# Set-up of the segment-sum matrices on GpSimd: one lump behind tile 7, or pieces behind tiles 1, 2, 3, 6 and 8

**Profile.** How to read it: one execution, slowest core, us unless ns; L and a number is a source line. 1 busy time by engine, 2 the same in 40 slices (tenths; PEclk the granted TensorE clock), 3 DMA queues, 4 the chain that set the end, 5 groups by cost and what they waited for, 6 DMA issues and landing times.

```text
span 1210.9 us, 22925 instructions; the slowest of 8 cores (1203.9 to 1210.9 us)
## 1 busy us (share of the span) xinstructions
PE 1112.3 (92%) x7263; PEld 567.0 (47%) x7394; DVE 651.6 (54%) x1115; ACT 472.6 (39%) x850; POOL 449.1 (37%) x599
## 2 busy tenths in 40 slices
PE   1799998899999799799999999999999999999994
PEld 0445556355555455344444454444444444444441
DVE  1467666579999675222223555345454545363557
ACT  3476564578888554122222434111111111112143
POOL 2402901445655464133222222333333333333253
PEclk9999999999999899889999999999999999999998
DMA  8992011202123560095503604342516161625034
GB/s 202 200 197 60 36 43 33 47 20 46 38 46 64 90 94 10 17 131 62 152 31 105 156 1 77 81 70 54 104 38 137 40 135 41 134 45 96 19 123 165
DMA packets 89520, 98.12 MB, mean 81 GB/s; under 512 B 10601, under 2 KB 69481, under 8 KB 89372
## 3 DMA queue, kind: packets, MB, share of 16 engines
q0 software_dynamic: 40144, 38.31, 22.8%
q1 hardware_dynamic: 49260, 58.33, 15.7%
HBM read 111.93 MB, written 24.63 MB: 113 GB/s over the span
## 4 chain that ended last, share of the span: by engine, by line
PE 54%; issue 1%; DVE 1%; ACT 1%; POOL 0%; POOLq 0%; DVEq 0%; ACTq 0%
PE bank L2307 19%; PE bank L2343 18%; PE bank L2286 4%; PE bank L2249 3%; PE bank L2257 3%; PE bank L2261 3%; PE bank L2253 2%; PE bank L2365 1%; DVE arena L2514 1%; PE bank L2332 1%; PE bank L2273 1%; ACT arena L2399 0%; DVE arena L2531 0%; ACT arena L2431 0%; DVE arena L2476 0%
## 5 line engine op out<-in xcount | busy, mean ns | idle before, releaser
L2307 PE MATMUL bank<-arena 128*128 128x512 bf16 (+1 forms) x1256 | 233.0, 342 | 2.9 <-ACT arena L2399 1.6
L2343 PE MATMUL bank<-arena 128*128 128x512 bf16 x998 | 223.9, 380 | 6.5 <-DVE arena L2514 4.1
L2574 POOL TENSOR_TENSOR arena<-arena 128x512 bf16<-128x512 bf16 x128 | 134.5, 1053 | 220.4 <-ACT arena L2411 220.4
L2411 ACT ACTIVATE arena<-bank 128x512 bf16<-128x512 f32 (+1 forms) x136 | 79.5, 584 | 349.7 <-PE bank L2307 346.7
L2514 DVE TENSOR_TENSOR arena<-arena,bank 128x512 f32<-128x512 f32 x256 | 174.4, 687 | 66.4 <-PE bank L2343 64.1
L2307 PEld LDWEIGHTS bank<-arena 128*128 128x128 bf16 x1280 | 107.7, 98 | 121.2 <-issue 2.0
L2343 PEld LDWEIGHTS bank<-arena 128*128 128x128 bf16 x1024 | 97.6, 98 | 122.7 <-issue 6.9
L2531 DVE SCALAR_TENSOR_TENSOR arena<-arena,bank 128x128 f32<-128x128 f32 x128 | 35.9, 343 | 150.1 <-PE bank L2365 150.1
L1289 PE MATMUL bank<-arena 128*128 128x512 bf16 x369 | 90.8, 385 | 2.3 <-PEq L411 1.5
L2588 POOL TENSOR_TENSOR arena<-arena 128x512 bf16<-128x512 f32 (+1 forms) x29 | 28.9, 1003 | 100.0 <-DVE arena L2453 75.5
L535 PE MATMUL bank<-arena 128*128 128x512 bf16 (+1 forms) x264 | 62.6, 387 | 3.2 <-DMA arena<-w_in 2.2
(11 more groups left out here) (255 smaller groups left out, 1764.9 us busy)
## 6 DMA issues: line engine op xcount, KB each, us to landing
arena<-xin SPq DMA_DIRECT2D x32, 512.0 KB, 9.4
arena<-w_up POOLq DMA_DIRECT2D x8, 1024.0 KB, 13.1
arena<-w_down POOLq DMA_DIRECT2D x8, 1024.0 KB, 18.5
arena<-sssm SPq DMA_DIRECT2D x16, 512.0 KB, 5.7
nss<-arena SPq DMA_DIRECT2D x16, 512.0 KB, 3.6
yout<-arena SPq DMA_DIRECT2D x16, 512.0 KB, 2.6
gzd<-arena SPq DMA_DIRECT2D x16, 256.0 KB, 2.2
arena<-ssmt POOLq DMA_DIRECT2D x16, 256.0 KB, 3.7
```

The costliest lines, as they stand in the source:

```text
L2307: i = e.matmul(banks[6 + m % 2][:, o:o + n], lhsT=wup[p % 2][:, kc, f * 128:(f + 1) * 128], rhs=hT[:, kc, c0:c0 + n], start=(kc == 0), sto ...
L2343: i = e.matmul(banks[down_bank[m]][:, :], lhsT=upT[k % 2][:, f, j0:j0 + 128], rhs=wdn[p % 2][:, f, half * 512:(half + 1) * 512], start=(f ...
L2411: e.activation(out=rl[m % 2][:, 0:c], in_=banks[6 + m % 2][:, 0:c], func=AF.Relu).then_inc(*rl_set.up(k, w))
L2574: i = e.tensor_tensor(out=upT[k % 2][:, w, 0:n], in0=r[:, 0:n], in1=r[:, 0:n], op=ALU.mult)
```

**Timings so far.**

| | us |
|---|---|
| median of 3 runs (lowest) | 1213.55 (1212.98) |
| the profiled execution, its own time | 1212.42 |
| its span on the slowest core (all cores) | 1210.9 (1203.9 to 1210.9) |
| busy: TensorE, VectorE, ScalarE, GpSimd | 1112.3, 651.6, 472.6, 449.1 |
| chain that ended last: share of TensorE | 54% |
| L1289, matmuls of the tiles' projections, x369 | 90.8 busy |
| L1299, matmuls of the tiles' convolution, x190 | 50.5 busy, 5.7 idle before, released by L1521 (5.5) |

**Task.**

```python
def _causal_conv(xbc, prev, w, bias):
    L = xbc.shape[1]
    xp = jnp.concatenate([prev, xbc], axis=1)
    y = xp[:, 0:L] * w[0]
    for i in range(1, CONV_W):
        y = y + xp[:, i:i + L] * w[i]
    return jax.nn.silu(y + bias), xp[:, -(CONV_W - 1):]

def _segsum_exp(a_cs):
    T = a_cs.shape[-1]
    diff = a_cs[..., :, None] - a_cs[..., None, :]
    mask = jnp.tril(jnp.ones((T, T), dtype=bool))
    return jnp.exp(jnp.where(mask, diff, -jnp.inf))

# in _ssd, for chunks of 128 tokens, 16 heads:
a_cs = jnp.cumsum((dt * a).reshape(b, nc, T, G, HG).transpose(0, 1, 3, 4, 2), axis=-1)
wmat = cb[:, :, :, None] * _segsum_exp(a_cs)
y_diag = jnp.einsum("bcghls,bcsghp->bclghp", wmat, x)
```

**Patch.** The instructions of the block `n == 7` are divided among `n` of 1, 2, 3, 6 and 8. One clearing and one identity copy of `acs2` come behind tile 1 and the other pair behind tile 2; the short rows behind tile 3; the mask values into `md` behind tile 6; the clearing of `hst_bf` behind tile 8. `mask_set` "prompt" is raised by the copy into `md`, now the last of them that chunk 0 needs. Signals and waits are otherwise the same, and so is every instruction's size.

```diff
-                        if n == 7:
-                            pool.wait_ge(zeroed, "md")
-                            e.tensor_copy(out=heads(md[0:64], 16), in_=NEG[0:64].unsqueeze(1).to_broadcast([64, 16, 128]))
+                        if n in (1, 2):
+                            half = n - 1
+                            cols = acs2[half][0:64, 0:2048].rearrange("p (c l) -> p c l", l=128)
+                            e.memset(acs2[half][0:64, :], 0.0).then_inc(*mask_zero.up(half))
+                            pool.wait_ge(mask_zero, half)
+                            e.tensor_copy(out=cols[:, :, 64 * half:64 * half + 64], in_=idb[0:64, 0:64].unsqueeze(1).to_broadcast([64, 16, 64])).then_inc(*mask_zero.up("id", half))
+                        if n == 3:
                             for half in range(2):
                                 cols = acs2[half][0:64, 0:2048].rearrange("p (c l) -> p c l", l=128)
-                                e.memset(acs2[half][0:64, :], 0.0).then_inc(*mask_zero.up(half))
-                                pool.wait_ge(mask_zero, half)
-                                e.tensor_copy(out=cols[:, :, 64 * half:64 * half + 64], in_=idb[0:64, 0:64].unsqueeze(1).to_broadcast([64, 16, 64])).then_inc(*mask_zero.up("id", half))
                                 pool.wait_ge(mask_zero, "id", half)
-                                i = e.memset(cols[0:1, :, 64 * half:64 * half + 1], 0.0)
+                                e.memset(cols[0:1, :, 64 * half:64 * half + 1], 0.0)
                             e.memset(acs2[0][0:64, 0:2048].rearrange("p (c l) -> p c l", l=128)[0:1, :, 64:128], 1.0)
-                            e.tensor_copy(out=acs2[0][0:64, 2048:2112], in_=idb[0:64, 0:64]).then_inc(*mask_set.up("prompt"))
+                            e.tensor_copy(out=acs2[0][0:64, 2048:2112], in_=idb[0:64, 0:64])
+                        if n == 6:
+                            pool.wait_ge(zeroed, "md")
+                            e.tensor_copy(out=heads(md[0:64], 16), in_=NEG[0:64].unsqueeze(1).to_broadcast([64, 16, 128])).then_inc(*mask_set.up("prompt"))
+                        if n == 8:
                             pool.wait_ge(ac_lo, 4)
                             e.memset(hst_bf, 0.0).then_inc(*zeroed.up("hst_bf"))
```

**Forecast.** TensorE was taken to set the pace in the second phase's opening. The terms 4.5 + 1.9 + 0.9 - 0.5 = 6.8 us, taken as 6.5, gave 1207 us, 0.5% faster; range 1203 to 1211.5 us.

**Outcome.** New time over old: 0.9957, so close to no change.

| | before | after |
|---|---|---|
| median of 9 runs, us | 1212.98 | 1208.44 |
| ratio, 95% interval | | 0.9957 [0.9943, 0.9971] |
| the profiled execution, its own time | 1212.42 | 1205.73 |
| its span on the slowest core (all cores) | 1210.9 (1203.9 to 1210.9) | 1204.2 (1198.7 to 1204.2) |
| mean span of the eight cores | 1207.0 | 1201.8 |

The change makes the kernel 0.43% faster, 5.2 us by the ratio, with an interval of 3.5 to 6.9 us. That is well within 2%. The medians include disturbed runs; the ratio leaves them out.

What follows compares the result with a forecast made beforehand.

Steps and rivals of the forecast that it cites:

- TensorE waits for the eviction and the eviction for GpSimd's copy, 4.5 us on the path: At tile 10, ScalarE's eviction waits for GpSimd's late copy and TensorE for the eviction: 4.52 us idle, to be saved.
- At full clock the work behind the wait would take 2.8 us less: Behind tile 10's wait, TensorE runs 3.7 us at clock 0.50 and 6.0 us at 0.85; full clock saves 1.9 and 0.9 us.
- The held adds on VectorE cost 0.5 us: At tiles 1, 2, 3 and 6 GpSimd's pieces hold VectorE's adds 1 to 1.5 us each; counted as 0.5 us lost.
- The pieces fall into GpSimd's idle time: Behind tiles 1, 2, 3 and 6 the moved work lies where GpSimd waits; next copies 1.7 us late (tile 2), 1 us (tile 6).
- Nearly all of it reaches the end: Chunks behind the opening are bound by TensorE, so of the 6.8 us sum 6.5 us should reach the kernel's end.
- The strongest way to the other side: Held VectorE adds reach TensorE through ScalarE's next activation, 4 x 1.3 us; the clock falls there instead: 1214 us or slightly more.

**Why the prediction was right, and which terms were off.**

Measured was 0.43% less time, 5.2 us by the ratio (3.5 to 6.9). The prediction said 6.5 us less, 1207 us, counted from 1213.55 us; the median was 1208.44 against 1212.98. The main cause is that GpSimd's 10.2 us of set-up no longer stand between two tiles' copies at a place where TensorE soon needs them. GpSimd saves the last columns of tile 8 in time, ScalarE evicts tile 10 in time, and TensorE's wait of 4.52 us ahead of tile 10's convolution is gone, with the low clock that followed it. The opening of the second phase shows it: from the first running-sum matmul (L1484) to the first difference matmul (L1314) a core took 42.99 us before and 36.55 us after. This distance is called the stretch below.

- **"TensorE waits for the eviction and the eviction for GpSimd's copy, 4.5 us on the path": right.** With that lump 2.3 us shorter at the same place the wait was 2.24 us. With its instructions divided over tiles 7 to 10, so that the tile copies get in between, the wait was 0.26 us, the stretch 37.2 us and the kernel 0.48% faster than before (0.32 to 0.63%).
- **"At full clock the work behind the wait would take 2.8 us less": right in kind, but it was 1.8 us.** From the start of tile 10's convolution to the first difference matmul TensorE took 4.7 us before on six cores and 3.8 us on two, whose clock came back sooner, and 2.7 us after: 2.0 and 1.1 us, 1.8 us on average. With the lump in place and TensorE kept busy by 20 additional matmuls the clock stayed at 1.00 and the stretch was 1.7 us shorter than before. The prediction read one of the six cores, and counted all the lost clock of stretches that reach to 252 us, 5 us past that matmul, as delay. On that core TensorE took 5.47 us from the start of tile 10's convolution to chunk 0's first projection before, most of it at 0.50, and 3.12 us after, 2.4 us less. As 5.47 is less than twice 3.12, a part of this work was not paced by the clock; which part was not tried. The Trainium skill, "TensorE: Matmul & The Clock Gate", section "What's actually happening", has this clock at half rate after idling and at full rate when busy; the rows agree, with 0.50 (1.2 GHz) and 1.00 (2.4 GHz).
- **"The held adds on VectorE cost 0.5 us": there, but free.** VectorE's bf16 add, 0.29 us when alone, took 1.36, 0.95 and 1.75 us beside the pieces behind tiles 1, 2 and 6; behind tile 3, where the prediction had a fourth, it took 0.28 us. Behind tile 6 the hold moves one tanh of ScalarE by 0.5 us, and TensorE does not see it: apart from an offset of 0.3 us its matmuls start at the same times before and after, from 211 us to tile 10. When the hold of 3.1 us was kept and only the lump divided, the stretch was 37.2 us, so VectorE's hold was no part of the loss. This term and the one above erred in opposite directions. That their sum, 6.8 us, came near the 6.4 us of the stretch is in part luck.
- **"The pieces fall into GpSimd's idle time": right where it counts.** Even 7.2 us in one lump behind tile 1 left 2.90 us of waiting there and gave a stretch of 36.6 us. The piece behind tile 2 made the next copies late, by 1.4 us where 1.7 us was forecast, and TensorE did not wait for them. Behind tile 6 the idle times that the prediction put at about 0.9 and 1.4 us were 0.77 and 1.44 us, and the next copy came 1.0 us late, as forecast.
- **"Nearly all of it reaches the end": right within what can be seen.** The eight cores' mean span fell by 5.1 us where the stretch gave 6.4. Of the difference, 0.5 us is that the cores reached the opening later in this execution (a mean of 202.4 against 201.8 us, ahead of anything changed), and 0.7 us is in the 728 to 729 us from the last chunk's difference matmul to the last of the MLP's second product. That part took 728.4 to 729.3 us in all six kernels with no order by the size of their gain. What makes it vary was not tried.
- **The strongest way to the other side**, that held adds reach TensorE and the clock falls earlier instead, did not come: the only wait of TensorE on ScalarE in the opening after the change is the 1.0 us at tile 6 that the kernel had before, and the clock is 1.00 from 200 to 250 us on the slowest core.

**What to carry to other kernels.**

Set-up work on an engine that also passes small pieces along a pipeline should stand where that engine waits for the pipeline, not where the pipeline will soon wait for it; its length matters only against the slack at that place. Here 7.2 us in one lump were free behind tile 1, and 10.2 us behind tile 7 cost 6.4 us. When a wait of TensorE is priced, add the low clock behind it, measured on more than one core: here 4.5 us of wait cost a further 1.7 to 1.8 us, and 2.1 to 2.2 us of wait a further 1.4.

**What the runs showed of the hardware.**

- With GpSimd's lump cut to 7.9 us TensorE's clock fell behind an idle time of 2.24 us (0.55 over the next 3.5 us). It did not fall when 20 matmuls whose result nobody reads filled a wait of 4.5 us, nor behind the 1.0 us wait at tile 6 (1.00). Behind the same 4.5 us of idle time it came back at different moments: on two of eight cores the work up to chunk 0 took 3.8 us, on the other six 4.7 us.
- VectorE's bf16 add was held beyond a single instruction of GpSimd. With a copy and a clearing back to back (before the change, from 231.20 to 234.88 us) it took 3.13 us, until the second had ended; after the change, where a wait of GpSimd on its own clearing comes between clearing and copy, the add got through there and took 1.36 us. That the gap is what lets it through is read from these rows; no run changed the gap alone. VectorE's multiply that reads a PSUM bank (L1716) took 0.75 us beside GpSimd's copies, as it did alone. This is the timeline of the kernel after, VectorE, while GpSimd clears from 204.03 to 205.88 and copies from 206.01:

```profile
204.66 1.36 DVE L1705 TENSOR_SCALAR arena<-arena 128x512 bf16<-128x512 bf16 x1 [3.64 <-ACT arena L1530]
206.14 0.75 DVE L1716 SCALAR_TENSOR_TENSOR arena<-bank,arena 128x512 bf16<-128x512 f32 x1
```

The Trainium skill, "SBUF — State Buffer", section "Who interferes with whom", says that the two engines share a pair of ports, and that when a VectorE instruction in a two-port mode contends for it with GpSimd, the one which comes second is blocked for the whole instruction of the first. The rows show a hold, and not the ports. Of the copy only 1.2 us were left when the add started, so its 3.13 us go beyond the one instruction that the page names.
